# Two product-key expert layers on one core: 112 instead of 96 gathered tokens, and an integer selection

## The chip, the cores and the metric

The kernel runs on one core of a Trainium2 chip. The metric is device time in microseconds (us), the median of three runs. Engines are named as in the profile: PE (matrix multiply), DVE (vector), ACT (activation), POOL and SP. In this layer POOL and SP do nothing but start DMA transfers.

## The reference

The program is two transformer-like blocks, one after the other, on 256 tokens of 1024 features in float32. Each ends in a product-key expert layer (PEER), which is what the change touches:

```python
q = (xb @ w_q).reshape(T, 8, 2, 128)
s = einsum('thid,hikd->thik', q, sub_keys)             # 8 heads x 2 x 128 scores
sv, si = top_k(s, 16)
cand = sv[..., 0, :, None] + sv[..., 1, None, :]       # 16x16 sums per head
cidx = si[..., 0, :, None] * 128 + si[..., 1, None, :]
cs, ci = top_k(cand, 16)
eidx = take_along_axis(cidx, ci)                       # 16 experts of 16384 per head
gate = softmax(cs)
act = gelu(einsum('td,thkd->thk', xb, u[eidx]))
out = einsum('thk,thkd->td', gate * act, v[eidx])
```

So each token needs 128 rows of `u` and 128 rows of `v`, chosen by its own scores.

## The kernel before

`peer_layer` (from L959) computes this in two ways at once.

- **Dense tokens** (160 of 256). All 16384 experts are computed, in 128 blocks of 128. `up(e)` (L1123) multiplies block e of `u` with the 160 tokens, ACT applies the gelu (`geld`, L1233 and L1235). From block 52 on, the gates are spread by one-hot products in groups of 4 tokens: `one_hots` on DVE (L1470), `weigh_hots` on ACT (L1243), `group` on PE (L1140), `evict` on ACT (L1251), `multiply` and `weigh` on DVE (L1479, L1487). Then `down(e)` (L1148) multiplies the 128 blocks of `v`. Each matmul has 160 columns, and each block is 8 matmuls, which the profile counts as 16, since a float32 matmul is issued as two.
- **Gathered tokens** (96 of 256). Their 96 x 128 expert rows are fetched by 96 indirect DMAs on POOL (L1075), each 128 rows of 8 KB (`u` and `v` side by side), into four buffers `expert_rows`. For each such fetch, a *pair*, DVE takes a dot product with the tokens (L1356), ACT makes the coefficient (L1257, L1259), and DVE adds the weighted rows to `pair_sum` (L1363). The 32 partitions beyond the 96 help with the remaining indices, in three turns of 32 pairs.

The `u` and `v` blocks (512 KB each) pass through `ring`, 8 slots of 512 KB that SP refills in a fixed order as PE frees them (L182, `refill`). 12 of the 128 `u` blocks ("ahead") do not pass through it: SP loads them during the query projections into the part of `expert_coef` that is not yet in use, for e = 0, 4, ..., 44.

The order of the pairs is written out by hand. The expert choice of tokens 0 to 127 (`select(0)`) must be complete before the first fetch: `listed` releases POOL. 12 pairs lie between the steps of `select(1)` on DVE, 38 between the groups of the up stage (one for every two blocks), and 46 beside the down stage. There POOL waits for PE's progress as well, so that the fetches do not crowd out the ring:

```python
if p > late + BUFFERS:
    pool.wait_ge(k.w_used.sem, k.w_used.at(11 * (p - late - BUFFERS) // 4))
```

`w_used` counts finished `down` blocks. The selection looks the expert numbers up in float32 (L1442 to L1450): for each of 8 x 16 chosen places it compares the place with 54 candidate positions, multiplies by the candidates' codes and sums. That scratch lies in `work`, which still holds the queries, so `select(0)` first waits for the last scores (`scored` at 8).

Of the kernel before, what the change touches and what calls it, by code (L numbers as in the profile page):

```python
# [16 lines left out]
I32 = mybir.dt.int32  # L17
# [29 lines left out]
GATHERED = 96  # L47
DENSE = TOK - GATHERED
GATES_FROM = 52
EARLY_PAIRS = 12  # L50
PAIR_FROM, PAIR_STEP = 15, 3
EXP_AFTER = (5, 43)
CHOICE_AFTER = (20, 53)
# [11 lines left out]
AHEAD, AHEAD_STEP = 12, 4  # L65
AHEAD_UPS = tuple(AHEAD_STEP * i for i in range(AHEAD))
# [66 lines left out]
NCONST = 6 * P + 2  # L133
# [822 lines left out]
def peer_layer(k, layer, gelu, gate, gain, shift, out=None):  # L956
# [5 lines left out]
    NP = GATHERED  # L962
# [12 lines left out]
    pairs_in = lambda e: range(EARLY_PAIRS + max(0, e - GATES_FROM) // 2, EARLY_PAIRS + max(0, e + 1 - GATES_FROM) // 2)  # L975
    pair_after = lambda e: [p for p in range(EARLY_PAIRS) if PAIR_FROM + PAIR_STEP * p == e] + list(pairs_in(e))
    late = EARLY_PAIRS + (NB - GATES_FROM) // 2

    with ExitStack() as ctx:
# [8 lines left out]
        whole = sb("picked_int", [P, P], I32)  # L988
        htok = sb("h_tokens", [P, D])
# [7 lines left out]
        extra = sb("extra_sum", [GATHERED, D])  # L997
# [15 lines left out]
        def ahead_tile(i):  # L1013

            return flat[:, i * D:(i + 1) * D]

        assert all(e * DENSE <= i * D and e < GATES_FROM for i, e in enumerate(AHEAD_UPS))
# [3 lines left out]
        top, posf, tot = above(PH, PK), above(PH, PK), above(2, PH)  # L1021
        qt = work[:, :].rearrange("p (c t) -> p c t", t=TOK)
        hot = work[:, 0:PH // 2 * PK * NCAND].rearrange("p (h k n) -> p h k n", h=PH // 2, k=PK)
        hots = work[:, :].rearrange("p (a b q n) -> p a b q n", a=2, b=BUF, q=GROUP)
        first, second = hots[:, 0, :, :, :], hots[:, 1, :, :, :]
        assert low[0] >= AHEAD * D
# [9 lines left out]
        front, back = slice(0, GATHERED), slice(GATHERED, TOK)  # L1036
# [12 lines left out]
        with nc.Block() as block:  # L1049
# [30 lines left out]
            def _(pe):  # L1080
# [30 lines left out]
                def up(e):  # L1111
# [10 lines left out]
                    for kk in range(KD):  # L1122
                        ins = nc.tensor.matmul(k.bank[e % 4][:, 0:DENSE], w[:, kk, :], k.h[:, kk, GATHERED:TOK],  # L1123
                                               start=kk == 0, stop=kk == KD - 1)
                    ins.then_inc(k.pre.sem, 1)

                def choice(tt):

                    pe.wait_ge(k.chosen.sem, k.chosen.at(tt + 1))
                    pe.wait_ge(k.copied.sem, k.copied.at(tt + 2))  # L1130
# [27 lines left out]
                def flip_gathered():  # L1158
                    pe.wait_ge(k.summed.sem, k.summed.at(1))
                    for n in range(2):  # L1160
                        for i in range(4):
                            ins = nc.tensor.transpose(k.bank[n][:, i * P:i * P + GATHERED],
                                                      acc[T, (4 * n + i) * P:(4 * n + i + 1) * P], k.const[T, 0:GATHERED])
                        ins.then_inc(k.flipped.sem, 1)
# [34 lines left out]
                for n in range(2):  # L1199
# [3 lines left out]
                    ins.then_inc(k.flipped.sem, 1)  # L1203
                for e in range(2, NB):
# [16 lines left out]
            def _(act):  # L1221
# [16 lines left out]
                def weigh_hots(g):  # L1238

                    act.wait_ge(k.hots.sem, k.hots.at(g + 1))  # L1240
                    for q in range(GROUP):
                        t = GATHERED + g * GROUP + q
# [19 lines left out]
                for tt in range(TT):  # L1262
# [8 lines left out]
                    for n in range(4 * tt, 4 * tt + 4):  # L1271
                        scores(n)
                for n in range(2):
                    act.wait_ge(k.flipped.sem, k.flipped.at(n + 1))
                    nc.scalar.activation(htok[T, n * 512:(n + 1) * 512], k.bank[6 + n][T, :], ACT.Copy)\
                        .then_inc(k.copied.sem, 1)
                for e in range(NB):
# [44 lines left out]
                rooted(root1[:, front], k.bank[2][:, 0:GATHERED]).then_inc(k.rooted.sem, 1)  # L1322
# [1292 lines left out]
```

## Time and profile before

| | us |
|---|---|
| median of 3 runs (1995.86 to 1997.77) | 1996.8 |
| the profiled execution's own time | 1996.52 |
| its span | 1994.7 |
| expert layer 1: first `up` to last `down` | 365.3 to 973.7 |
| expert layer 2: first `up` to last `down` | 1381.3 to 1985.2 |

Busy shares over the span: PE 96%, PE weight load 90%, DVE 63%, ACT 24%, POOL 18%. The trace moved 604.92 MB by DMA, a mean of 303 GB/s. In the windows below, the DMA share can pass 1, because packets of two queues overlap on an engine; `idle before` is the time that an engine stood still before an instruction, and after the arrow stands what ended it.

### The profile page before, as it was taken

How to read it: one execution, taken by the hardware profiler on the slowest of the kernel's cores; microseconds unless marked ns; L12 is line 12 of the kernel's file. 1: busy time of each engine (PE TensorE's matmuls, PEld its weight loads, DVE VectorE, ACT ScalarE, POOL GpSimd, SP SyncE). 2: the span in 40 equal slices, each digit the busy share in tenths (PEclk: the TensorE clock that was granted, in tenths of full speed). 3: DMA queues.
4: the chain of work that ended last, by engine and by line, in shares of the span. 5: the costliest groups of instructions: out<-in, count | busy, mean ns of one | idle time of the engine just before them, and what ended most of it. 6: DMA issues, size and time to landing. Idle time of an engine off the chain costs nothing. (4 is left out here: it accounts for less than half of the span.)

```text
span 1994.7 us, 32912 instructions
## 1 busy us (share of the span) xinstructions
PE 1915.8 (96%) x12937; PEld 1796.1 (90%) x12937; DVE 1265.6 (63%) x2827; ACT 471.2 (24%) x1646; POOL 351.1 (18%) x304
## 2 busy tenths in 40 slices
PE   7989999999999999999899988999999999999998
PEld 5877779999999999999888566899999999999998
DVE  6358323898788844444499974218997888644443
ACT  3013312223544300001211023012224444100001
POOL 0100000022323311111000730000222323311120
PEclk9989999999999999999999998999999999999999
DMA  8962249798999999999443120378899999999995
GB/s 312 422 267 85 91 173 360 256 380 319 399 394 385 404 415 413 414 414 413 160 144 140 64 95 1 106 269 332 335 334 367 397 388 400 410 413 414 414 414 218
DMA packets 123354, 604.92 MB, mean 303 GB/s; under 512 B 14588, under 2 KB 16796, under 8 KB 83136
## 3 DMA queue, kind: packets, MB, share of 16 engines
q1 hardware_dynamic: 90832, 379.62, 49.4%
q0 software_dynamic: 30800, 222.07, 27.8%
q8 instruction: 103, 1.69, 0.3%
q10 hardware_dynamic: 1568, 1.12, 0.2%
q14 instruction: 51, 0.42, 0.1%
HBM read 600.14 MB, written 2.62 MB: 302 GB/s over the span
## 5 line engine op out<-in xcount | busy, mean ns | idle before, releaser
L1148 PE MATMUL bank<-expert_coef,ring 128*128 128x160 f32 x4096 | 560.8, 299 | 6.3 <-DMA ring<-in_uv 3.2
L1148 PEld LDWEIGHTS bank<-expert_coef,ring 128*128 128x128 f32 x4096 | 556.9, 190 | 9.5 <-DMA ring<-in_uv 5.8
L1123 PE MATMUL bank<-h,ring 128*128 128x160 f32 x3712 | 521.7, 299 | 0.0
L1123 PEld LDWEIGHTS bank<-h,ring 128*128 128x128 f32 x3712 | 508.1, 190 | 0.0
L1075 POOL DMA_INDIRECT expert_rows<-in_uv,pair_index x192 | 275.8, 1436 | 1274.5 <-DVEq L1504 469.5
L1356 DVE CUSTOM_DVE_ANT_0 expert_rows<-expert_rows,h_tokens 128x1024 f32<-128x1024 f32 x192 | 234.6, 1222 | 226.9 <-DMA expert_rows<-in_uv,pair_index 226.8
L1363 DVE SCALAR_TENSOR_TENSOR pair_sum<-expert_rows,pair_coef,pair_sum 128x1024 f32<-128x1024 f32 x192 | 246.3, 1283 | 57.1 <-ACT pair_coef L1259 55.7
L1257 ACT ACTIVATE pair_act<-pair_dot 128x1 f32<-128x1 f32 x192 | 38.8, 202 | 516.9 <-DVE pair_dot L1356 516.6
L1090 PE MATMUL bank<-h,ring 128*128 128x128 f32 x1024 | 119.2, 280 | 6.1 <-ACT h L1266 3.8
L1090 PEld LDWEIGHTS bank<-h,ring 128*128 128x128 f32 x1024 | 118.7, 196 | 7.0 <-issue 7.0
L1235 ACT ACTIVATE expert_coef<-bank 128x160 f32<-128x160 f32 (+28 forms) x254 | 65.7, 261 | 157.0 <-PE bank L1123 156.9
L1243 ACT ACTIVATE work<-work,choice 128x128 f32<-128x128 f32 x320 | 102.0, 406 | 0.0
L1470 DVE TENSOR_TENSOR work<-const,choice 128x1024 f32<-128x1024 f32 x80 | 97.2, 1220 | 0.4 <-DVE picked L1462 0.4
L1140 PE MATMUL bank<-work 128*128 128x128 f32 x640 | 84.8, 275 | 5.5 <-ACT work L1243 5.5
L1140 PEld LDWEIGHTS bank<-work 128*128 128x128 f32 x640 | 79.3, 191 | 6.4 <-ACT work L1243 6.4
L1649 PE MATMUL bank<-h,ring 128*128 128x272 f32 (+1 forms) x320 | 73.4, 393 | 7.0 <-PEq L1049 7.0
L1649 PEld LDWEIGHTS bank<-h,ring 128*128 128x128 f32 x320 | 61.8, 193 | 18.5 <-issue 7.2
L1233 ACT ACTIVATE expert_act<-bank 128x4 f32<-128x4 f32 (+24 forms) x150 | 35.7, 238 | 166.1 <-PE bank L1123 164.4
L392 PE MATMUL bank<-h,ring 128*128 128x256 f32 x320 | 72.0, 387 | 2.5 <-issue 2.5
L392 PEld LDWEIGHTS bank<-h,ring 128*128 128x128 f32 x320 | 61.4, 193 | 13.6 <-issue 5.2
L1479 DVE TENSOR_TENSOR expert_coef<-bank,expert_coef 128x212 f32<-128x212 f32 (+19 forms) x80 | 42.3, 528 | 48.1 <-ACT expert_coef L1251 48.1
L1930 POOL TENSOR_TENSOR mixed<-s_z,s_rot 128x256 f32<-128x256 f32 x64 | 49.0, 785 | 99.9 <-DVE s_z L1904 99.9
(385 smaller groups left out, 2013.1 us busy)
## 6 DMA issues: line engine op xcount, KB each, us to landing
ring<-in_uv SPq DMA_DIRECT2D x256, 512.0 KB, 13.7
ring<-in_ut SPq DMA_DIRECT2D x232, 512.0 KB, 7.1
ring<-in_dense SPq DMA_DIRECT2D x96, 1024.0 KB, 4.9
ada<-in_ada POOLq DMA_DIRECT2D x16, 1024.0 KB, 17.5
expert_coef<-in_ut SPq DMA_DIRECT2D x24, 512.0 KB, 8.4
ada<-in_ada SPq DMA_DIRECT2D x8, 1024.0 KB, 23.5
expert_rows<-in_uv,pair_index POOLq DMA_INDIRECT x192, 9.4
bias_rows<-proj_t POOLq DMA_DIRECT2D x1, 1536.0 KB, 6.5
```

The costliest lines, as they stand in the source:

```text
L392: return nc.tensor.matmul(k.bank[j % BANKS][:, 0:TOK], w[:, kk, (j % 2) * P:(j % 2 + 1) * P], k.h[:, kk, 0:TOK], start=kk == 0, stop=kk == ...
L1075: pool.indirect_dma_start(rows[:, p % BUFFERS, :], None, table, bass.IndirectOffsetOnAxis(pindex[:, p:p + 1], 0))\
L1090: ins = nc.tensor.matmul(k.bank[c % 4][:, 0:P], w[:, kk, (c % 2) * P:(c % 2 + 1) * P], k.h[:, kk, tt * P:(tt + 1) * P], start=kk == 0, sto ...
L1123: ins = nc.tensor.matmul(k.bank[e % 4][:, 0:DENSE], w[:, kk, :], k.h[:, kk, GATHERED:TOK], start=kk == 0, stop=kk == KD - 1)
L1140: ins = nc.tensor.matmul(k.bank[b][:, q * P:(q + 1) * P], second[:, g % BUF, q, :], first[:, g % BUF, q, :], start=True, stop=True)
L1148: ins = nc.tensor.matmul(down_bank(i), w[:, i * P:(i + 1) * P], A[:, e, :], start=e == 0 and i % 3 == 0, stop=e == NB - 1, skip_group_chec ...
L1235: ins = nc.scalar.activation(A[:, e, t:], k.bank[e % 4][:, t:DENSE], gelu)
L1243: ins = nc.scalar.activation(first[:, g % BUF, q, :], first[:, g % BUF, q, :], ACT.Copy, scale=k.choice[:, 2, t:t + 1])
L1356: nc.vector.tensor_tensor_reduce(u, u, htok[:, :], 1.0, 0.0, ALU.mult, ALU.add, dots[:, p:p + 1])\
L1363: nc.vector.scalar_tensor_tensor(acc[:, :], rows[:, p % BUFFERS, D:], pcoef[:, p:p + 1], acc[:, :], ALU.mult, ALU.add).then_inc(k.added.se ...
L1470: nc.vector.tensor_tensor(hots[:, :, g % BUF, :, :], iota.unsqueeze(1).unsqueeze(1).broadcast_to(shape), k.choice[:, 0:2, t:t + GROUP].uns ...
L1649: ins = nc.tensor.matmul(out, left, right, start=kk == 0, stop=kk == KD - 1)
```

## The change

1. `GATHERED` stays 96, and 16 more tokens (`SHARED`) are gathered. Each is spread over 8 partitions, so their 128 experts take 16 more pairs: 112 pairs a layer. Dense matmuls have 144 columns, and there are 36 groups of 4 tokens instead of 40. The shared tokens are copied to all partitions (`hpart`, by 8 more transposes), their indices are rearranged by two small DMAs on ACT, and their sum is folded by a constant matrix at the end.
2. The look-up of expert numbers uses int32: place x 16384, xor with position x 16384 + code, and a minimum. Its scratch for `select(0)` is in `expert_rows`, not in `work`.
3. 18 pairs instead of 12 lie in `select(1)`; in the up stage there are 3 pairs for 5 blocks (44), and 50 beside the down stage. The gates begin at block 54.
4. 10 `u` blocks instead of 12 are loaded ahead, for the blocks 12, 17, ..., 45.

```diff
-GATHERED = 96
-DENSE = TOK - GATHERED
-GATES_FROM = 52
-EARLY_PAIRS = 12
-EXP_AFTER = (5, 43)
+GATHERED, SHARED = 96, 16
+FRONT = GATHERED + SHARED
+DENSE = TOK - FRONT
+PARTS = P // SHARED
+GATES_FROM = 54
+EARLY_PAIRS = 18
+EXP_AFTER = (5, 38)
-AHEAD, AHEAD_STEP = 12, 4
-AHEAD_UPS = tuple(AHEAD_STEP * i for i in range(AHEAD))
+AHEAD_UPS = (12, 17, 21, 24, 27, 31, 35, 38, 41, 45)
-    NP = GATHERED
+    NP = GATHERED + SHARED
...
-    late = EARLY_PAIRS + (NB - GATES_FROM) // 2
+    pairs_by = lambda e: EARLY_PAIRS + 3 * max(0, e - GATES_FROM) // 5
+    late = pairs_by(NB)
...
                     if p > late + BUFFERS:
-                        pool.wait_ge(k.w_used.sem, k.w_used.at(11 * (p - late - BUFFERS) // 4))
+                        pool.wait_ge(k.w_used.sem, k.w_used.at(12 * (p - late - BUFFERS) // 5))
+                    if p == BUFFERS - 1:
+                        pool.wait_ge(k.copied.sem, k.copied.at(4))
+                    if p == GATHERED:
+                        pool.wait_ge(k.shared_dma, 32 * int(layer))
...
-                        ins = nc.tensor.matmul(k.bank[e % 4][:, 0:DENSE], w[:, kk, :], k.h[:, kk, GATHERED:TOK],
+                        ins = nc.tensor.matmul(k.bank[e % 4][:, 0:DENSE], w[:, kk, :], k.h[:, kk, FRONT:TOK],
...
+                nc.scalar.activation(replica.rearrange("p k (q i) -> p k q i", q=SHARED),
+                                     k.h[:, :, GATHERED:FRONT].unsqueeze(3).broadcast_to([P, KD, SHARED, PARTS]), ACT.Copy)\
+                    .then_inc(k.replicated.sem, 1)
...
-                    dve.wait_ge(k.scored.sem, k.scored.at(8))
                     for half in range(2):
-                        for h in range(PH // 2):
-                            ch(nc.vector.tensor_tensor(hot[:, h, :, :], posf[:, 4 * half + h, :].unsqueeze(2).broadcast_to(shape),
-                                                       iota[:, 0:NCAND].unsqueeze(1).broadcast_to(shape), ALU.is_equal))
-                        for h in range(PH // 2):
-                            ch(nc.vector.tensor_tensor(hot[:, h, :, :], hot[:, h, :, :],
-                                                       code[:, 4 * half + h, :].unsqueeze(1).broadcast_to(shape), ALU.mult))
-                        ch.then(nc.vector.tensor_reduce(picked[:, 0, 64 * half:64 * half + 64],
-                                                        hot.rearrange("p h k n -> p (h k) n"), AX.X, ALU.add))
+                        for h in range(0, PH // 2, 2):
+                            ch(nc.vector.tensor_tensor(look[:, h:h + 2, :, :], place[:, heads, :].unsqueeze(3).broadcast_to(shape),
+                                                       coded[:, heads, :].unsqueeze(2).broadcast_to(shape), ALU.bitwise_xor))
+                            early(tt)
+                        ch.then(nc.vector.tensor_reduce(index[:, tt, 64 * half:64 * half + 64],
+                                                        look.rearrange("p h k n -> p (h k) n"), AX.X, ALU.min))
+                        early(tt)
...
-                    for g in groups_after(e - 2):
+                    for g in groups_after(e - 3):
                         multiply(g)
```

What moves is best seen in the order of instructions. First DVE, the end of `select(0)` up to the list that releases POOL. Before:

```order
L1433 TENSOR_TENSOR expert_coef<-expert_coef 128x128
L1442 TENSOR_TENSOR work<-expert_coef,const 128x864 x4
L1447 TENSOR_TENSOR work<-work,expert_coef 128x864 x4
L1450 TENSOR_REDUCE picked<-work 128x64
L1442 TENSOR_TENSOR work<-expert_coef,const 128x864 x4
L1447 TENSOR_TENSOR work<-work,expert_coef 128x864 x4
L1450 TENSOR_REDUCE picked<-work 128x64
L1453 CAST expert_index<-picked 128x128
```

The same place in the changed kernel (its line numbers are those of the changed file):

```order
L1488 TENSOR_TENSOR expert_coef<-expert_coef 128x128
L1498 TENSOR_TENSOR expert_rows<-expert_coef 128x1728 x2
L1502 TENSOR_REDUCE expert_index<-expert_rows 128x64
L1498 TENSOR_TENSOR expert_rows<-expert_coef 128x1728 x2
L1502 TENSOR_REDUCE expert_index<-expert_rows 128x64
L1505 TENSOR_SCALAR picked_int<-expert_index 128x128
```

Sixteen passes of 864 elements became four of 1728, with two reductions as before, and the scratch moved from `work` to `expert_rows`.

The second place is POOL's queue in an expert layer, with what each fetch waits for. Before:

```order
L1075 DMA expert_rows<-in_uv,pair_index 128x2048 [waits listed]
L1075 DMA expert_rows<-in_uv,pair_index 128x2048 x3
L1075 DMA expert_rows<-in_uv,pair_index 128x2048 [waits added] x51
L1075 DMA expert_rows<-in_uv,pair_index 128x2048 [waits w_used,added] x41
```

And in the changed kernel:

```order
L1090 DMA expert_rows<-in_uv,pair_index 128x2048 [waits listed]
L1090 DMA expert_rows<-in_uv,pair_index 128x2048 x2
L1090 DMA expert_rows<-in_uv,pair_index 128x2048 [waits copied]
L1090 DMA expert_rows<-in_uv,pair_index 128x2048 [waits added] x63
L1090 DMA expert_rows<-in_uv,pair_index 128x2048 [waits w_used,added] x29
L1090 DMA expert_rows<-in_uv,pair_index 128x2048 [waits shared_dma,w_used,added]
L1090 DMA expert_rows<-in_uv,pair_index 128x2048 [waits w_used,added] x15
```

Of 112 fetches, 45 are now paced by the down stage (41 of 96 before), and 67 come before that pacing (55 before).

## Rows read from the trace of the kernel before

**Rows 1.** The page, parts 1 and 2: busy shares, then 40 slices.
```profile
PE 1915.8 (96%) x12937; PEld 1796.1 (90%) x12937; DVE 1265.6 (63%) x2827; ACT 471.2 (24%) x1646; POOL 351.1 (18%) x304
...
DMA  8962249798999999999443120378899999999995
```

**Rows 2.** The page, part 5: the groups of this layer.
```profile
L1148 PE MATMUL bank<-expert_coef,ring 128*128 128x160 f32 x4096 | 560.8, 299 | 6.3 <-DMA ring<-in_uv 3.2
...
L1356 DVE CUSTOM_DVE_ANT_0 expert_rows<-expert_rows,h_tokens 128x1024 f32<-128x1024 f32 x192 | 234.6, 1222 | 226.9 <-DMA expert_rows<-in_uv,pair_index 226.8
L1363 DVE SCALAR_TENSOR_TENSOR pair_sum<-expert_rows,pair_coef,pair_sum 128x1024 f32<-128x1024 f32 x192 | 246.3, 1283 | 57.1 <-ACT pair_coef L1259 55.7
...
L1904 DVE TENSOR_TENSOR_SCAN s_z<-s_radius,s_tin 128x272 f32<-128x272 f32 x32 | 37.6, 1174 | 0.0
```

**Rows 3.** Windows of layer 1, then layer 2: busy us by engine, PEclk, DMA share, GB/s.
```profile
394.00:480.00 86.00, 86.00 (x636) 86.00 (x635) 82.72 (x269) 20.07 (x68) 21.77 (x15) 1.00 0.94 355
480.00:685.00 205.00, 201.51 (x1537) 200.78 (x1536) 168.48 (x271) 98.12 (x428) 63.22 (x38) 1.00 0.99 387
685.00:930.00 245.00, 242.65 (x1777) 241.58 (x1778) 112.23 (x135) 21.48 (x87) 48.37 (x43) 1.00 1.02 414
...
1403.00:1491.00 88.00, 88.00 (x651) 88.00 (x650) 84.31 (x277) 20.09 (x66) 20.64 (x14) 1.00 0.92 346
1491.00:1699.00 208.00, 205.26 (x1567) 204.78 (x1566) 171.44 (x280) 98.49 (x428) 63.29 (x38) 1.00 0.99 385
1699.00:1949.00 250.00, 247.31 (x1811) 245.91 (x1810) 114.94 (x141) 22.66 (x92) 56.45 (x44) 1.00 1.02 414
```

**Rows 4.** The ring's tile, 720 to 920 us: PE's waits, landing times.
```profile
  DMA ring<-in_uv: 4.0, 6
...
DMA to landing us min/median/max: 12.2/13.8/15.9
```

**Rows 5.** DMA issues and rates: 366 to 394 us; 1350 to 1375 us; 50 to 75 us.
```profile
ring<-in_ut SPq DMA_DIRECT2D x10, 512.0 KB, 3.3
...
DMA packets 1819, 10.22 MB, mean 409 GB/s; under 512 B 201, under 2 KB 201, under 8 KB 947
...
DMA packets 1449, 10.58 MB, mean 423 GB/s; under 512 B 159, under 2 KB 159, under 8 KB 159
```

**Rows 6.** PE in order of time: start, us, engine, line, operation, idle before.
```profile
367.51 2.34 PE L1123 MATMUL bank<-h,ring 128*128 128x160 f32 x16
369.69 1.04 PE L1201 MATMUL bank<-const,h 128*96 128x128 f32 x8
...
483.45 1.16 PE L1140 MATMUL bank<-work 128*128 128x128 f32 x8 [1.56 <-ACT work L1243]
...
964.98 8.89 PE L1148 MATMUL bank<-expert_coef,ring 128*128 128x160 f32 x64
973.70 4.51 PE L1155 MATMUL bank<-work,ones 128*128 128x160 f32 x32
```

**Rows 7.** DVE in order of time: the first selection and the first pair.
```profile
332.29 3.20 DVE L1384 MAX8 expert_coef<-expert_coef 128x8 f32<-128x128 f32 x16 [30.63 <-ACT expert_coef L1224]
...
365.54 3.96 DVE L1442 TENSOR_TENSOR work<-expert_coef,const 128x864 f32<-128x864 f32 x4 [4.15 <-PE bank L1102]
369.54 3.96 DVE L1447 TENSOR_TENSOR work<-work,expert_coef 128x864 f32<-128x864 f32 x4
373.54 3.75 DVE L1450 TENSOR_REDUCE picked<-work 128x64 f32<-128x3456 f32 x1
...
389.11 0.23 DVE L1453 CAST expert_index<-picked 128x128 int32<-128x128 f32 x1
...
390.98 0.29 DVE L1462 TENSOR_TENSOR picked<-picked,expert_coef 128x128 f32<-128x128 f32 x1
...
396.87 0.91 DVE L1349 MEMSET pair_sum<- 128x1024 f32 x1 [0.35 <-DVE expert_coef L1384]
397.81 0.93 DVE L1350 COPY h_tokens<-h_tokens 32x1024 f32<-32x1024 f32 x1
...
400.67 0.08 DVE L1356 DVE_READ_ACCUMULATOR2_ANT pair_dot<- 128x1 f32 x1
```

**Rows 8.** POOL in order of time: first and last fetch of layer 1.
```profile
393.43 1.02 POOL L1075 DMA_INDIRECT expert_rows<-in_uv,pair_index  x1 [276.51 <-DVEq L1504]
...
933.08 0.94 POOL L1075 DMA_INDIRECT expert_rows<-in_uv,pair_index  x1 [3.41 <-PE bank L1148]
```

**Rows 9.** ACT in order of time: the copies that `copied` counts.
```profile
370.32 1.08 ACT L1275 ACTIVATE h_tokens<-bank 96x512 f32<-96x512 f32 x2 [4.19 <-PE bank L1201]
```

More of the change, by code:

```diff
@@ L1013, in ahead_tile @@
         def ahead_tile(i):
-            return flat[:, i * D:(i + 1) * D]
-        assert all(e * DENSE <= i * D and e < GATES_FROM for i, e in enumerate(AHEAD_UPS))
+            at = low[0] - (AHEAD - i) * D
+            return flat[:, at:at + D]
         s = above(TT, NC2, NKEYS)
@@ L1203, in _ @@
                     ins.then_inc(k.flipped.sem, 1)
+                for n in range(2):
+                    for i in range(4):
+                        if n == i == 0:
+                            pe.wait_ge(k.replicated.sem, k.replicated.at(1))
+                        ins = nc.tensor.transpose(k.bank[4 + n][:, i * P:(i + 1) * P], replica[:, 4 * n + i, :], k.const[:, C_ID])
+                    ins.then_inc(k.flipped.sem, 1)
                 for e in range(2, NB):
@@ L1275, in _ @@
                     nc.scalar.activation(htok[T, n * 512:(n + 1) * 512], k.bank[6 + n][T, :], ACT.Copy)\
+                        .then_inc(k.copied.sem, 1)
+                for n in range(2):
+                    act.wait_ge(k.flipped.sem, k.flipped.at(n + 3))
+                    nc.scalar.activation(hpart[:, n * 512:(n + 1) * 512], k.bank[4 + n][:, :], ACT.Copy)\
                         .then_inc(k.copied.sem, 1)
@@ L1374, in pair, with early @@
                     dot(p)
-                def early(p, tt):
-                    if tt == 1:
+                spots = iter(range(EARLY_PAIRS))
+                def early(tt):
+                    p = next(spots, None) if tt == 1 else None
+                    if p is not None:
                         pair(p)
@@ L1453, in select @@
-                    ch.then(nc.vector.tensor_copy(index[:, tt, :], picked[:, 0, :]))
+                        look = looked[tt]
+                        for h in range(0, PH // 2, 2):
+                            shape = [P, 2, PK, NCAND]
+                            heads = slice(PH // 2 * half + h, PH // 2 * half + h + 2)
+                            ch(nc.vector.tensor_tensor(look[:, h:h + 2, :, :], place[:, heads, :].unsqueeze(3).broadcast_to(shape),
+                                                       coded[:, heads, :].unsqueeze(2).broadcast_to(shape), ALU.bitwise_xor))
+                            early(tt)
@@ L1507, in _ @@
                 select(1)
+                for p in spots:
+                    pair(p)
                 for g in groups_after(GATES_FROM) + groups_after(GATES_FROM + 1):
@@ L1600, in peer_layer @@
         sig.advance(NP)
-    for sig in (k.listed, k.summed):
+    for sig in (k.listed, k.summed, k.replicated):
         sig.advance(1)
```

129 lines of the change are left out of this document (78 added, 51 removed).

## The prediction, made before the changed kernel was run

> **What bounds the kernel now.** I read the page first: PE is busy 96% of the span, and the DMA digits are 9 nearly throughout both expert layers [rows 1]. Two resources at their end at once is the case in which a shift from one to the other must be priced on both. So I took windows by stage next [rows 3]. Early in a layer (394 to 480 us) the DMAs move 355 GB/s, in the up stage 387, in the down stage 414, with a share of 1.02; layer 2 gives 346, 385 and 414. PE is busy in all of them. Is 414 what the kernel asks for or what the DMAs can give? It asks for this: from the 6th late pair on, POOL releases one fetch (1.049 MB) for 11/4 down blocks (0.524 MB each). A block takes 2.18 us (from 367.51 to 369.69, [rows 6]), so 1.049 + 2.75 x 0.524 = 2.49 MB in 6.0 us, or 415 GB/s. The landing times tell the rest. A ring block lands 3.3 us after its issue where the DMAs are slack [rows 5], and 13.8 us after it in the down stage, always between 12.2 and 15.9, and PE waits for the ring 6 times [rows 4]; all its waits before down products come to only 6.3 us in the two layers [rows 2]. With 8 slots of 2.18 us the lead is 17.4 us, so most of it is used up. A queue that neither drains nor grows in 200 us means that the supply is the demand within a per cent. I take 414 GB/s as the cap. PE bounds, and the DMAs stand right behind it.
>
> **The change, part by part, for one layer.** I follow one clock: when is the last fetch issued, and what is left then? In layer 1 that was at 933.1 us [rows 8], at 112 of 128 down blocks (11 x 41 // 4), and the last down block ended at 973.7 [rows 6]. After the change it comes at 108 blocks (12 x 45 // 5).
>
> *PE's saving.* Eight 128-column products (L1201) take 0.87 us, 0.109 per instruction, against 2.18/16 = 0.136 with 160 columns [rows 6]: the cost goes with the columns, and 144 columns take 1.96 us a block. 256 blocks x 0.22 = 56 us a layer, and 4 groups fewer another 3.5. If PE were alone, this would be the gain.
>
> *What the DMAs are asked for.* In the up stage now 3 fetches and 5 blocks, 5.77 MB, in 5 x 1.96 us plus 2.4 groups of 0.87, that is 11.9 us: 485 GB/s. In the down stage one fetch for 2.4 blocks, 2.31 MB in 4.70 us: 491 GB/s. Both are beyond 414. PE will wait for the ring, and most of the 56 us is not had. The clock is then set by bytes at 414 GB/s, a fetch 2.53 us and a block 1.27:
> - 16 more fetches: +40.5 us.
> - 4 down blocks fewer before the last fetch: -5.1.
> - Ring blocks left when the fetches begin. Before: 12.5 blocks were done at 393.4 (28.1 us after the first began, less 0.87 for the transposes), 4 of them ahead, so 116 - 8.5 = 107.5 up blocks. After: 7.6 are done at 382 and none is ahead, so 118 - 7.6 = 110.4. Three more: +3.8.
> - Fetches begin earlier. The look-up took from 365.54 to 389.11, twice 3.96 + 3.96 + 3.75 and the gaps [rows 7]. Now it is four xors of 1728 elements and two reductions. The trace has no xor and no int32 operation of this size. From below, a large elementwise pass must cost something, and at half the row of 864 elements per element it would be 1.0 us; from above, the dearest DVE pass per element is the scan, 1174 ns for 272 [rows 2], which would be 7.5 us for 1728. I take the nearest row, twice 864 elements: 2.0 to 2.1 us. The minimum I take as the sum, 3.75, with the same bounds per element. 4 x 2.1 + 2 x 3.75 = 15.9 against 23.5, and 0.4 us for making the codes: -7.2. The scratch no longer waits for the last scores, 4.15 us [rows 7]. Together -11.4 (at the bounds -15.6 and +10).
> - The idle DMA time that the further fetches fill. 86 us at 355 and 205 us at 387 GB/s are 86 x (1 - 355/414) + 205 x (1 - 387/414) = 12.3 + 13.4 = 25.7 us; layer 2 gives 29 with 3 us that lie before its first fetch. -26.
> - What stays idle after. The first rows must arrive, and at block 54 PE meets DVE. DVE needs from 382: select(1) 47.6 us (the first one ran from 332.29 to 391.3 with 4.15 of waiting, 54.8, less 7.2 [rows 7]), 18 pairs of 1.22 + 0.08 + 1.28 = 46.4 [rows 2, 7], the first clearing and copy 1.8, two one-hots 2.4, in all 98.2, so 480.2, and ACT 1.3 more; PE could be there at 473. PE waits about 8 us where it waited 1.56 [rows 6], and with a full ring the DMAs then have only fetches to do. Between 0 and 12 us; I take +5.
>
> The sum is +6.8 us. The tail behind it is 20 blocks x 1.96 = 39.2 us instead of 16 x 2.18 = 34.9: +4.3. A layer becomes 11.1 us longer, two 22.2.
>
> The rest costs nearly nothing. 8 more transposes are 0.87 us of PE in each layer, hidden once the bytes decide. The two ACT DMAs move 8 KB each at block 22, and POOL needs them only at pair 96. The fourth fetch waits for `copied` at 4, the last of four copies by ACT, of which the two there are now end at 371.4 [rows 9]; two more of 0.55 us are done 8 us before `listed`. Fetch 96 waits for a DMA done hundreds of us earlier. `multiply` one block later gives slack. 10 blocks ahead instead of 12 spare the queries 1 MB, in which PE did not wait; they are counted above. DVE's work in the up stage rises from 168 us [rows 3] by 6 pairs (15.5) and falls by 4 groups (7) to about 177 of 205: it does not bind while the DMAs do.
>
> From the profiled execution's own 1996.5 us (span 1994.7 and 1.8 around it) the sum is 2018.7; the median of the runs shown is 0.3 higher. I predict 2019 us.
>
> *A rule weighed.* The rows show 414 GB/s for the mix and 423 for 8 KB rows alone [rows 3, 5]. The Trainium skill, "DMA: Bandwidth & Descriptors", section Specifications, puts the fabric's ceiling at 435 GB/s and the HBM limit of a core at about 358. The second is contradicted by the 414 here, as its note on a core that streams alone allows. By the first the 228 MB between first and last fetch of a layer (worked out under the rivals) would take an estimated 27 us less than at 414, and a layer would become 11 - 27 = -16 us: an estimated 1965 us. That is the far end of the first rival below, whose own price is worked out from rows.
>
> **The rivals.**
> - *The DMAs can give more when more is queued.* For it: 423 GB/s at 50 to 75 us [rows 5], and 346 to 387 earlier in the layer at a share near 1, so that a share near 1 is no proof of a cap. Against it: 13.8 us landing and 6 waits of PE at 414 [rows 4]. Price: the bytes between first and last fetch (218 ring blocks less some 5 already there, and 110.5 fetches: 228 MB) take 551 us at 414, 539 at 423, 530 at 430. A layer changes by 11 - 12 = -1 or 11 - 21 = -10 us: 1995 or 1977. I name 1985 for it. It decides from a rate of 422 in the down stage.
> - *The fetches are hidden altogether.* PE's 56 + 3.5 us come back, less 0.9 for the transposes and about 22 for waits on DVE between block 54 and the end of the up stage: 1996.5 - 2 x 37 = 1923. Against it stand the 485 and 491 GB/s.
> - *The early phase jams* (slower than forecast). With 4 buffers and 18 pairs in select(1), a fetch that shares the DMAs with the ring lands late, DVE stands, ACT waits at block 38 for DVE's shifted scores (43 before), PE stops four banks later, the ring is full and the DMAs idle. A stretch of selection (2.1 us) and a pair (2.58) make 4.7 us; if a fetch takes 6.1, 18 of them put block 54 off by 25 us, of which I count half as lost to the DMAs: 12 more a layer, 2043.
> - *The xor is as dear as the scan.* Fetches start at 403: 21 us more a layer, 2061.
> - *Neither side wins.* At a rate near 421 the saved PE time pays for the bytes just so, and less than 0.2% changes.
>
> **How the numbers follow.** What a measurement of this kernel can tell from no change is about 0.2%, 4 us. The forecast, bytes at 410 to 417 GB/s, holds 2005 to 2035 and gets 0.58; the jam 0.15; the dear xor 0.03; the rate near 421 0.07; a rate above that 0.13; all hidden 0.04. Slower is 0.76, the same 0.07, faster 0.17. For the 8 in 10 the range takes in the rate near 421 and the upper part of the faster case, and above it the jam: 1988 to 2043.
>
> **What would show it.** Right: 410 GB/s or more in every window from 400 to 930 us; ring blocks of the down stage land after 16 us or more; the ring's share of PE's waits grows from 3.2 us [rows 2] to tens of us; PE stands still some 75 us in each layer (619 us, less 256 x 1.96, 36 x 0.87 and 8 for transposes and sums), most of it for the ring, directly or through DVE's late rows; the 144-column products start 0.1225 us apart; the first fetch is 11 us earlier after the first up block. Each xor shows its price by itself. Wrong: landing times near 10 us with a rate above 420; a PE that still does not wait for the ring; DMA rates under 400 in the down stage, which would mean that pairs or DVE decide; or block 54 reached much later than 120 us after the first up block.

## The result and the profile after

The changed kernel takes **2023.2 us** (median of 4 runs, 2021.0 to 2025.6) against 1997.3 for the kernel before in runs beside it: a ratio of **1.0116** [1.0094, 1.0138]. It is slower by about 26 us by the medians; the forecast was 22 slower. The profiled execution took 2025.6 us with a span of 2023.8, that is 29.1 more than before's.

First the page, parts 1 and 2: busy shares, then 40 slices of the granted clock, of the DMA share and of GB/s.

```profile
PE 1845.4 (91%) x12921; PEld 1696.5 (84%) x12921; DVE 1296.2 (64%) x2857; ACT 465.5 (23%) x1670; POOL 392.8 (19%) x336
...
PEclk9989999999999999999999998999999999999999
DMA  8962249899999999999444120378999999999995
GB/s 315 422 251 84 95 166 359 314 413 415 415 415 415 415 412 415 413 415 399 157 146 144 63 93 1 117 278 320 407 414 416 414 415 415 413 414 413 413 414 205
```

PE's busy time fell by 70 us [rows 1] and the time still rose. The GB/s row says why: in every slice that lies whole between the first and the last fetch of a layer it stands at 407 to 416. By the prediction's working the kernel asks for 485 to 491 GB/s, and it gets 416 at most: that is how a cap looks. The DMA digit is no such proof: it was 9 before as well [rows 1], at 346 to 387 GB/s [rows 3].

The groups of the page's part 5:

```profile
L1163 PE MATMUL bank<-expert_coef,ring 128*128 128x144 f32 x4096 | 525.6, 288 | 70.9 <-DMA ring<-in_uv 68.4
...
L1138 PE MATMUL bank<-h,ring 128*128 128x144 f32 x3776 | 490.4, 288 | 31.2 <-DMA ring<-in_ut 29.2
```

Before down products PE stood 6.3 us [rows 2] and before up products not at all, by this line of the page of before:

```profile
L1123 PE MATMUL bank<-h,ring 128*128 128x160 f32 x3712 | 521.7, 299 | 0.0
```

Now it is 70.9 and 31.2, nearly all for the ring. The windows of layer 1 answer to [rows 3], same columns:

```profile
368.00:387.00 19.00, 19.00 (x160) 19.00 (x159) 15.27 (x21) 10.06 (x19) 0.00 (x0) 1.00 0.86 275
387.00:484.00 97.00, 92.40 (x748) 91.58 (x748) 91.27 (x279) 22.44 (x91) 32.41 (x21) 1.00 1.01 407
484.00:700.00 216.00, 195.36 (x1539) 188.08 (x1538) 185.28 (x292) 91.56 (x415) 79.00 (x48) 1.00 1.02 415
700.00:943.00 243.00, 213.99 (x1658) 205.40 (x1658) 113.90 (x137) 22.39 (x90) 46.23 (x44) 1.00 1.02 412
943.00:990.00 47.00, 46.01 (x382) 45.58 (x381) 14.93 (x40) 7.14 (x22) 0.77 (x1) 1.00 0.73 274
```

355, 387 and 414 GB/s have become 407, 415 and 412. Between the first and the last fetch go 97 x 407 + 216 x 415 + 243 x 412, or 229 MB; 228 were forecast. Of the 622 us in these windows PE's weight loads are busy 549.6 and its products 566.8, so PE stands for 72 or 55 us, by which row is read (the end of a product is modelled and hides a part of each wait). The forecast's own way of counting, 622 less 256 x 1.96, 36 x 0.87 and 8, gives 81. The ring's tile from 720 to 920 us answers to [rows 4]; the last row is the issues from 484 to 700 us (KB each, median us from issue to landing):

```profile
  DMA ring<-in_uv: 52.3, 58
...
DMA to landing us min/median/max: 12.9/15.7/18.5
...
ring<-in_ut SPq DMA_DIRECT2D x65, 512.0 KB, 19.4
```

6 waits have become 58. A slot is asked for again when its block is done, and that next block is wanted seven blocks later. At 414 GB/s a block takes 13.9/5 = 2.8 us in the up stage (5.77 MB for five) and 5.57/2.4 = 2.3 us in the down stage (2.31 MB for 2.4), so seven are 19.5 and 16.2 us. Blocks land after 19.4 and 15.7: PE takes each when it comes. (Before, seven blocks of 2.18 us were 15.3 us, and a block landed after 13.8.)

In order of time PE, DVE, POOL and ACT show the steps one by one (start, us, engine, line, idle before and its end):

```profile
368.29 4.09 PE L1138 MATMUL bank<-h,ring 128*128 128x144 f32 x32
...
483.75 1.16 PE L1155 MATMUL bank<-work 128*128 128x128 f32 x8 [2.93 <-ACT work L1270]
...
969.57 1.88 PE L1182 MATMUL bank<-const,extra_sum 128*128 128x16 f32 x16
...
982.61 8.02 PE L1163 MATMUL bank<-expert_coef,ring 128*128 128x144 f32 x64
990.46 4.10 PE L1170 MATMUL bank<-work,ones 128*128 128x144 f32 x32
```

```profile
364.88 3.83 DVE L1498 TENSOR_TENSOR expert_rows<-expert_coef 128x1728 int32<-128x1728 int32 x2
368.75 3.75 DVE L1502 TENSOR_REDUCE expert_index<-expert_rows 128x64 int32<-128x3456 int32 x1
...
384.02 0.28 DVE L1511 TENSOR_REDUCE expert_coef<-picked 128x8 f32<-128x128 f32 x1 [2.83 <-ACT picked L1321]
```

```profile
387.04 1.02 POOL L1090 DMA_INDIRECT expert_rows<-in_uv,pair_index  x1 [268.33 <-DVEq L1555]
...
942.83 0.94 POOL L1090 DMA_INDIRECT expert_rows<-in_uv,pair_index  x1 [4.94 <-PE bank L1163]
```

```profile
373.82 1.08 ACT L1310 ACTIVATE h_shared<-bank 128x512 f32<-128x512 f32 x2
```

Four down blocks take 7.85 us (982.61 to 990.46), 1.96 each, as forecast. Two xors take 3.83 us, 1.9 each, and the minimum 3.75, both as priced. ACT's fourth copy is done at 374.9, 12 us before the first fetch.

Counted from each layer's first up block, in us (layer 1; layer 2), read from such rows:

| | before | after | change | forecast |
|---|---|---|---|---|
| first fetch | 28.1; 28.1 | 18.8; 18.7 | -9.3; -9.4 | -11.4 |
| last fetch | 567.7; 567.4 | 574.5; 573.5 | +6.8; +6.2 | +6.8 |
| last down block's end | 608.4; 603.9 | 622.2; 616.7 | +13.8; +12.8 | +11.1 |

The layers make 26.6 of the 29.1 us. The rest lies before layer 1: its first up block starts at 368.3 instead of 365.3 (the first row of [rows 6] is its second block). That start lay between 364.2 and 369.9 in the traces of this study, and in a second trace of the changed kernel at 365.9, so I put it down to no edit.

### The profile page after: what moved, and what is told of

It is laid out like the page before. It is cut to its first block and busy times, and to the rows that moved or that the text cites. A ratio compares the mean times of both kernels' runs of the same rounds, so it can differ in the third digit from the quotient of the medians.

```text
span 2023.8 us, 32991 instructions
## 1 busy us (share of the span) xinstructions
PE 1845.4 (91%) x12921; PEld 1696.5 (84%) x12921; DVE 1296.2 (64%) x2857; ACT 465.5 (23%) x1670; POOL 392.8 (19%) x336
## 3 DMA queue, kind: packets, MB, share of 16 engines
q10 hardware_dynamic: 2144, 1.16, 0.3%
## 5 line engine op out<-in xcount | busy, mean ns | idle before, releaser
L1163 PE MATMUL bank<-expert_coef,ring 128*128 128x144 f32 x4096 | 525.6, 288 | 70.9 <-DMA ring<-in_uv 68.4
L1163 PEld LDWEIGHTS bank<-expert_coef,ring 128*128 128x128 f32 x4096 | 506.9, 190 | 89.0 <-DMA ring<-in_uv 83.2
L1090 POOL DMA_INDIRECT expert_rows<-in_uv,pair_index x224 | 317.4, 1417 | 1247.6 <-DVE pair_sum L1410 488.8
L1138 PE MATMUL bank<-h,ring 128*128 128x144 f32 x3776 | 490.4, 288 | 31.2 <-DMA ring<-in_ut 29.2
L1138 PEld LDWEIGHTS bank<-h,ring 128*128 128x128 f32 x3776 | 470.1, 190 | 43.0 <-DMA ring<-in_ut 40.0
L1105 PEld LDWEIGHTS bank<-h,ring 128*128 128x128 f32 x1024 | 118.7, 196 | 7.0 <-issue 7.0
L1270 ACT ACTIVATE work<-work,choice 128x128 f32<-128x128 f32 x288 | 92.0, 406 | 0.1
L1521 DVE TENSOR_TENSOR work<-const,choice 128x1024 f32<-128x1024 f32 x72 | 87.5, 1218 | 0.0
L1402 DVE CUSTOM_DVE_ANT_0 expert_rows<-expert_rows,h_shared 128x1024 f32<-128x1024 f32 x32 | 39.3, 1227 | 73.8 <-DMA expert_rows<-in_uv,pair_index 73.7
L1155 PEld LDWEIGHTS bank<-work 128*128 128x128 f32 x576 | 70.1, 191 | 11.3 <-ACT work L1270 9.0
L1699 PEld LDWEIGHTS bank<-h,ring 128*128 128x128 f32 x320 | 62.0, 194 | 18.2 <-issue 6.8
L396 PEld LDWEIGHTS bank<-h,ring 128*128 128x128 f32 x320 | 61.5, 193 | 13.7 <-issue 5.3
L1260 ACT ACTIVATE expert_act<-bank 128x8 f32<-128x8 f32 (+35 forms) x146 | 33.2, 228 | 162.3 <-PE bank L1138 162.1
L1286 ACT ACTIVATE pair_coef<-pair_act,pair_gate 128x1 f32<-128x1 f32 x224 | 66.1, 295 | 7.3
## 6 DMA issues: line engine op xcount, KB each, us to landing
ring<-in_uv SPq DMA_DIRECT2D x256, 512.0 KB, 15.7
```

The costliest lines, as they stand in the source:

```text
L396: return nc.tensor.matmul(k.bank[j % BANKS][:, 0:TOK], w[:, kk, (j % 2) * P:(j % 2 + 1) * P], k.h[:, kk, 0:TOK], start=kk == 0, stop=kk == ...
L1090: pool.indirect_dma_start(rows[:, p % BUFFERS, :], None, table, bass.IndirectOffsetOnAxis(pindex[:, p:p + 1], 0))\
L1105: ins = nc.tensor.matmul(k.bank[c % 4][:, 0:P], w[:, kk, (c % 2) * P:(c % 2 + 1) * P], k.h[:, kk, tt * P:(tt + 1) * P], start=kk == 0, sto ...
L1155: ins = nc.tensor.matmul(k.bank[b][:, q * P:(q + 1) * P], second[:, g % BUF, q, :], first[:, g % BUF, q, :], start=True, stop=True)
L1163: ins = nc.tensor.matmul(down_bank(i), w[:, i * P:(i + 1) * P], A[:, e, :], start=e == 0 and i % 3 == 0, stop=e == NB - 1, skip_group_chec ...
L1270: ins = nc.scalar.activation(first[:, g % BUF, q, :], first[:, g % BUF, q, :], ACT.Copy, scale=k.choice[:, 2, t:t + 1])
```

## The experiments

The theory: the DMAs give 414 GB/s, the change asks for 485 to 491, so the bytes of 16 more fetches are paid in full and PE's saving is mostly lost. Rivals: the cost of a fetch lies in its instruction or its pairs on DVE and not in bytes; the early phase decides; the look-up was what held the kernel. Each ratio is to the kernel before on the same chip. "Last fetch" and "end" count from the layer's first up block, as above.

**Are the bytes what costs? (half rows in the last 16 pairs)**

```diff
-                    pool.indirect_dma_start(rows[:, p % BUFFERS, :], None, table,
+                    wide = 2 * D if p < GATHERED else D
+                    src = table if p < GATHERED else table.rearrange("e (a d) -> (e a) d", a=2)
+                    pool.indirect_dma_start(rows[:, p % BUFFERS, 0:wide], None, src,
```

> The changed kernel, but the 16 added fetches of a layer bring 4 KB rows instead of 8 KB (the rows are others, so the output of the 16 shared tokens is left wrong); DVE, ACT and PE do exactly the same. Theory, bytes at 414 GB/s set the clock: 8.4 MB less a layer is 20.3 us less, 2023 - 40 = 1983 us, DMA still at 410 or more, PE still waiting for the ring. Rival, the number of pairs or DVE's chain decides: no change, 2023. A size between would mean that part of the loss is not bytes.

Measured: 1996.1 us where 1983 was expected, ratio 0.9985 [0.9965, 1.0004]. The end lies 14.8 and 13.4 us a layer earlier than in the changed kernel, not 20.3. The last stretch of layer 1 in windows, and two of POOL's fetches there:

```profile
683.00:790.00 107.00, 90.50 (x702) 86.83 (x702) 57.00 (x69) 10.73 (x44) 25.28 (x20) 1.00 1.02 414
790.00:925.00 135.00, 128.46 (x1033) 126.71 (x1033) 67.95 (x80) 12.68 (x51) 30.18 (x26) 1.00 1.01 400
...
858.46 1.53 POOL L1092 DMA_INDIRECT expert_rows<-in_uv,pair_index  x1 [2.55 <-PE bank L1165]
...
915.64 1.21 POOL L1092 DMA_INDIRECT expert_rows<-in_uv,pair_index  x1 [4.94 <-PE bank L1165]
```

With half rows, a fetch and its 2.4 blocks are 1.78 MB in 4.70 us: a demand of 379 GB/s, below 414. PE sets the pace there (128.5 of 135 us busy), and a fetch costs its 2.4 blocks, 4.70 us (from 858.46 to 915.64 there are 12 fetches, 4.77 us each), where at the cap it cost 2.31 MB, 5.57. So 16 x 0.87 = 13.9 us is what halving can save when the halves stand together, and that is what came. By the words of the expectation a size between would speak for a loss that is not all bytes. The account by PE's pace was worked out after the run; the next one tests it.

**The same bytes saved where demand stays above the cap (every third late fetch halved)**

```diff
-                    pool.indirect_dma_start(rows[:, p % BUFFERS, :], None, table,
+                    half = p >= late and (p - late) % 3 == 0
+                    wide = D if half else 2 * D
+                    src = table.rearrange("e (a d) -> (e a) d", a=2) if half else table
+                    pool.indirect_dma_start(rows[:, p % BUFFERS, 0:wide], None, src,
```

> The changed kernel with 17 of its 50 late fetches, every third, bringing 4 KB rows (others than the right ones; those tokens come out wrong). Halving the last 16 fetches in a row gave 13 to 15 us a layer and not the 20.3 of their bytes. If that was because a fetch of 0.52 MB for 12/5 blocks asks only for 379 GB/s, so that PE set the pace there, the same bytes spread out must give all of it: three fetches ask for 6.4 MB in 14.1 us, 453 GB/s, still over 414. 17 x 1.27 = 21.5 us a layer, 43 in all: 1978 to 1984 us. Rival, bytes count only in part wherever they are: 26 to 32 us in all, 1990 to 1997.

The changed kernel, unedited, ran again beside it:

> The changed kernel once more, to stand beside the others of this call on one chip: 2018 to 2026 us, ratio 1.010 to 1.013.

Measured: 1982.8 us, ratio 0.9909 [0.9892, 0.9927], against 2022.2 and 1.0112 [1.0096, 1.0127] for the changed kernel: 39.4 us less, 20.3 and 19.8 by layer. The full price of the bytes would be 43. The down stage still runs at the cap:

```profile
685.00:922.00 237.00, 222.44 (x1740) 214.99 (x1741) 125.98 (x151) 23.89 (x96) 54.20 (x47) 1.00 1.02 412
```

Instructions and pairs are those of the changed kernel, and so is the number of DMA packets (128,539 in both traces); only bytes left it (638.5 MB to 620.7). The rival by which the cost lies elsewhere in a fetch falls.

**The narrow dense part alone (144 columns, 36 groups, no further fetches)**

```diff
+FRONT = 112
-DENSE = TOK - GATHERED
+DENSE = TOK - FRONT
...
-AHEAD, AHEAD_STEP = 12, 4
+AHEAD, AHEAD_STEP = 10, 4
```

> The kernel before with 144 dense columns and 36 groups, and its fetches as they were; tokens 96 to 111 are left out of the expert layers, and 10 blocks are loaded ahead instead of 12. This is PE's saving alone. If PE bounded the kernel before and the DMAs could follow: 59 us a layer less, 1997 - 118 = 1879 us. Theory, 414 GB/s is the cap: only the idle DMA time of the up stage (13 us) and a part of the early one can be used, and 16 blocks of tail are 3.5 us shorter, so some 20 us a layer, 1955 us (1940 to 1970), with the down stage at 412 to 417 GB/s, PE waiting for the ring, and ring blocks landing after 15 us or more.

Measured: 1975.1 us where 1940 to 1970 was expected, ratio 0.9854 [0.9812, 0.9896]; 12.0 and 9.2 us a layer, not 20, of the 59 that PE saves. The windows, then PE's longest wait:

```profile
398.00:488.00 90.00, 79.33 (x638) 78.75 (x637) 87.01 (x274) 19.06 (x72) 22.80 (x16) 0.96 0.95 374
488.00:676.00 188.00, 185.11 (x1485) 181.76 (x1484) 157.46 (x259) 88.50 (x399) 61.95 (x38) 0.99 0.99 399
676.00:928.00 252.00, 229.02 (x1796) 221.98 (x1797) 112.01 (x136) 21.91 (x88) 48.57 (x43) 1.00 1.02 414
```

```profile
486.24 2.08 PE L1141 MATMUL bank<-work 128*128 128x128 f32 x8 [7.38 <-ACT work L1244]
```

Down stage: 414, the cap of before. The idle that could be filled was 25.7 us a layer; 90 x (1 - 374/414) + 188 x (1 - 399/414) = 15.5 are still there, which the expectation had left out. They lie around block 52 (from 520 us on the rate is 414 or more):

```profile
480.00:490.00 10.00, 3.76 (x16) 3.76 (x17) 9.03 (x17) 2.49 (x10) 3.36 (x2) 0.55 0.56 185
490.00:500.00 10.00, 10.00 (x76) 9.64 (x76) 4.75 (x11) 5.25 (x23) 1.68 (x1) 0.94 0.75 266
```

The waits from 395 to 488 us (total, times, longest) say who is late:

```profile
ACT pair_act L1258 <- DVE pair_dot L1357: 56.7, 12, 9.1
DVE expert_rows L1357 <- DMA expert_rows<-in_uv,pair_index: 1.3, 1, 1.3
```

DVE is busy 87 of 90 us and waited for rows once, 1.3 us. ACT waited for DVE's dot products up to 9.1 us at a time; in ACT's order the gelus of the next blocks stand behind each pair's coefficient, so PE, a few blocks on, stood too: 10.7 us in all. The rows came in time; DVE's work is what is late.

**The look-up, alone and taken back**

In the kernel before, the integer look-up alone:

```diff
-                                ch(nc.vector.tensor_tensor(hot[:, h, :, :], posf..., ALU.is_equal))
-                                ch(nc.vector.tensor_tensor(hot[:, h, :, :], hot[:, h, :, :], code..., ALU.mult))
-                        ch.then(nc.vector.tensor_reduce(picked[:, 0, ...], hot..., AX.X, ALU.add))
+                            ch(nc.vector.tensor_tensor(look[:, h:h + 2, :, :], place..., coded..., ALU.bitwise_xor))
+                        ch.then(nc.vector.tensor_reduce(index[:, tt, ...], look..., AX.X, ALU.min))
```

> The kernel before with the integer look-up alone (scratch for the first selection in expert_rows, four xors of 1728 elements and a minimum, no wait for the last scores). Theory: PE bounds this kernel, the fetches begin 9 us earlier and nothing else moves; PE's waits at block 52 were 1.5 to 3 us, so 0 to 2 us a layer: same, 1996 to 2000 us where before is 1999.6. Rival, the selection's time is on the path by itself: 9 to 16 us a layer, 1968 to 1982.

Measured: 2000.7 us, ratio 1.0005 [0.9990, 1.0020]. The first fetch starts 8.9 us earlier and the end hardly moves (608.0; 605.2, before 608.4; 603.9). PE bounds there, and the fetches were already hidden.

```profile
385.00:484.00 99.00, 97.45 (x718) 97.20 (x717) 80.42 (x263) 23.20 (x79) 23.74 (x16) 1.00 0.94 349
```

In the changed kernel, the reverse of that diff:

> The changed kernel with the float look-up of before (scratch in work, wait for the last scores, is_equal, multiply and add); pairs stay at the same number of places. Theory: fetches begin 9 us later, which costs the DMAs 9 x (1 - 275/414) = 3 us, and DVE is 16 us late at block 54, where PE stands with a full ring and the DMAs have fetches alone, 4 to 9 us. 7 to 12 us a layer, 2037 to 2047. Rival, the selection is hidden behind the bytes: 2023.

Measured: 2056.1 us where 2037 to 2047 was expected, ratio 1.0270 [1.0231, 1.0310]; the end lies 14.0 and 14.4 us a layer later, not 7 to 12. The same edit is worth nothing under one bound and about 31 us under the other (1.6% between the two ratios). Its windows, then PE's waits in the whole run (us in total, times, longest) and those of ACT and DVE from 395 to 500 us:

```profile
395.00:485.00 90.00, 81.00 (x640) 80.63 (x639) 88.32 (x273) 19.69 (x76) 28.83 (x19) 0.96 0.98 383
485.00:698.00 213.00, 192.70 (x1490) 186.45 (x1489) 184.22 (x296) 93.56 (x422) 76.81 (x46) 0.98 1.00 403
```

```profile
PE bank L1135 <- ACT expert_coef L1259: 22.2, 6, 6.7
PE bank L1152 <- ACT work L1267: 10.7, 4, 4.3
ACT pair_act L1281 <- DVE pair_dot L1399: 74.8, 18, 13.4
DVE expert_rows L1399 <- DMA expert_rows<-in_uv,pair_index: 0.5, 1, 0.5
```

The windows account for the loss in layer 1: 90 x (1 - 383/414) + 213 x (1 - 403/414) = 12.4 us of idle DMA time where the changed kernel has 1.6, and 9.3 us of later fetches at 275 GB/s are 3.1; together 13.9. The changed kernel has 1.9 us of PE's first kind of wait. This is the jam of my third rival in its effect, but not by the links that I gave it: DVE waited for rows once, 0.5 us, and ACT never waited for shifted scores. With the fetches 9.3 us later and a look-up on DVE that takes 23.6 us instead of 15.3, the dot products come late; ACT waits 13.4 us for the first of them (7.8 in the changed kernel), with the gelus of the next blocks behind it, and PE stands 6.7 us. The faster look-up keeps the changed kernel clear of it.

**Fewer early pairs (12 for 18)**

```diff
-EARLY_PAIRS = 18
+EARLY_PAIRS = 12
...
-                        pool.wait_ge(k.w_used.sem, k.w_used.at(12 * (p - late - BUFFERS) // 5))
+                        pool.wait_ge(k.w_used.sem, k.w_used.at(11 * (p - late - BUFFERS) // 5))
```

> The changed kernel with 12 early pairs instead of 18; the six go to the down stage (56 late, 11/5 blocks each, last fetch at block 112). Theory: the DMAs have less to do before block 54 (some 385 GB/s in place of 407 to 411, 7 us idle), DVE is free earlier and PE does not wait at block 54, and the later last fetch gives 2 to 3 us back: 2 to 7 us a layer slower, 2026 to 2036. Rival, the 18 early pairs jam DVE and cost more than they bring: faster than the changed kernel, under 2018.

Measured: 2046.7 us where 2026 to 2036 was expected, ratio 1.0220 [1.0203, 1.0238]; the end lies 11.3 and 9.7 us a layer later than in the changed kernel.

```profile
389.00:488.00 99.00, 94.59 (x758) 94.18 (x757) 79.80 (x262) 21.25 (x79) 23.62 (x16) 0.98 0.97 371
488.00:685.00 197.00, 182.09 (x1447) 176.01 (x1445) 169.97 (x274) 89.94 (x409) 71.41 (x43) 1.00 0.99 402
```

99 x (1 - 371/414) + 197 x (1 - 402/414) = 16 us of unused DMA time, where the changed kernel has under 2 and 7 were expected. The hole is where DVE has no pair to take: POOL issues one fetch between 455 and 493 us, and the rate there is 298 and then 284 GB/s. Six fetches left a stretch with room in it for one that has none. The 18 pairs are a good part of the change; so many further tokens are the bad one.

**Where is the right split? (104 and 100 tokens)**

```diff
-GATHERED, SHARED = 96, 16
+GATHERED, SHARED = 96, 8
...
-    pairs_by = lambda e: EARLY_PAIRS + 3 * max(0, e - GATES_FROM) // 5
+    pairs_by = lambda e: EARLY_PAIRS + max(0, e - GATES_FROM) // 2
...
-                        pool.wait_ge(k.w_used.sem, k.w_used.at(12 * (p - late - BUFFERS) // 5))
+                        pool.wait_ge(k.w_used.sem, k.w_used.at(5 * (p - late - BUFFERS) // 2))
```

> 104 gathered tokens instead of 112: SHARED = 8, each spread over 16 partitions, 152 dense columns, 104 pairs a layer: 18 early, one for two blocks in the up stage (37), 49 late, one for 5/2 down blocks. Theory of bytes: 8 fetches fewer are -20.3 us, two down blocks more before the last fetch +2.5, tail of 18 blocks at 2.07 us instead of 20 at 1.96 -1.9: a layer 602.5 instead of 622, 1984 us, faster than both. PE's own work is 256 x 2.07 + 38 x 0.87 + 10 = 573 us, so the DMAs still decide. Rival, the cost lies in the handling of the shared tokens and not in the bytes: at or above 2010.

Measured: 1994.5 us, ratio 0.9966 [0.9949, 0.9984]. The layers take 605.3 and 602.4 us, about the 602.5 of the expectation; its 1984 us took both layers of the changed kernel for 622, and the second is 616.7. PE's waits for the ring fell to 31 us in both layers together, and early and up stages run at 406 to 408 GB/s. With 4 instead of 8 (100 tokens, 156 columns, the pace 14/5, and the integer scratch laid over `top_pos`):

> 100 gathered tokens: SHARED = 4, each over 32 partitions, 156 dense columns, 100 pairs (18 early, 37 in the up stage, 45 late at 14/5 blocks each, last fetch at block 112); picked_int shares memory with top_pos. By bytes a layer is 602.5 (104 tokens, measured 602 to 605) less 4 fetches, -10.1, with a tail as long: 593. PE's own work is 256 x 2.12 + 39 x 0.87 + 10 = 587 and 3 to 5 us of waits. So both limits meet at 592 to 596 us: 1972 to 1982 us, faster than before. Rival, PE's waits for DVE and ACT grow when both are tight: 1985 to 1992.

and once more:

> The 100-token kernel again, for its size against before and the changed kernel on one chip: 1978 to 1985 us, ratio 0.989 to 0.994.

Measured: 1981.6 us, ratio 0.9912 [0.9888, 0.9936], and 1982.1, **0.9899 [0.9885, 0.9912]**. It beats both kernels, the one before by 0.9 and 1.0%. In the page of the second run:

```profile
L1163 PE MATMUL bank<-expert_coef,ring 128*128 128x156 f32 x4096 | 550.0, 297 | 11.9 <-DMA ring<-in_uv 8.7
L1138 PE MATMUL bank<-h,ring 128*128 128x156 f32 x3776 | 517.2, 296 | 0.0
```

```profile
388.00:486.00 98.00, 98.00 (x742) 98.00 (x741) 94.25 (x281) 23.78 (x86) 32.31 (x22) 1.00 1.01 404
486.00:681.00 195.00, 191.97 (x1495) 191.46 (x1494) 159.87 (x262) 94.98 (x416) 60.95 (x37) 1.00 1.00 399
681.00:927.00 246.00, 241.26 (x1801) 238.79 (x1801) 113.45 (x136) 21.38 (x86) 48.14 (x42) 1.00 1.02 414
```

PE stands 12 us before down products and never before up products, with the DMAs at 399 to 414 GB/s. So the two limits nearly meet here: the early pairs and the quick look-up fill DMA time that stood idle, and PE's saving from four tokens is about what the bytes allow. That reading is argued from the windows; 96 tokens with both were not run.

**A last fetch at a later block (104 and 112 tokens)**

```diff
-                        pool.wait_ge(k.w_used.sem, k.w_used.at(5 * (p - late - BUFFERS) // 2))
+                        pool.wait_ge(k.w_used.sem, k.w_used.at(13 * (p - late - BUFFERS) // 5))
```

> 104 gathered tokens with 13/5 blocks for a late fetch instead of 5/2: last fetch at block 114, not 110. As for the 112 tokens: +5.1 and 4 x 2.07 = -8.3, 3 us a layer, 1988 us where 5/2 gave 1994.5. Rival, the last sum is too late at block 120: 1994 or more.

> The changed kernel with the late fetches paced at 5/2 down blocks each instead of 12/5, so that the last one is issued at block 112 instead of 108. Theory: the DMAs idle in the tail (232 to 274 GB/s there). Four more blocks before the last fetch cost 5.1 us, four fewer behind it save 4 x 1.96 = 7.8: 2 to 3 us a layer, some 5 us under the changed kernel, ratio 1.009 where it had 1.0116. Rival, the last sum then comes too late for PE at block 120: the same as the changed kernel or slower.

Measured: with 104 tokens 1986.5 us, ratio 0.9943 [0.9924, 0.9961], where the earlier pace gave 0.9966: the intervals overlap, the traces show the end 3.1 and 4.0 us a layer earlier. With 112 tokens (5/2 for 12/5) 2020.2 us, 1.0114 [1.0096, 1.0132] against 1.0112: not told apart, where 1.009 was expected. In the traces the last fetch comes 5.5 and 5.8 us later than in the repeat of the changed kernel, the tail shortens by about 7, and the end moves 1.5 us forward. So the pace is worth little at 112 tokens: what the tail gives, the time before the last fetch mostly takes, since the bytes stay.

## Why the prediction was right, and where its sizes were off

- *414 GB/s is a cap.* Right. With 58 waits of PE for the ring in 200 us the rate stays at 407 to 415 in every stage. The rival "more when more is queued" needed 422. One sign was not met to the letter: blocks of the down stage were to land after 16 us or more and landed after 15.7. By the Trainium skill, "DMA: Bandwidth & Descriptors", section Specifications, the fabric's ceiling is 435 GB/s; this mix of ring blocks and fetches reached 95% of that with PE waiting for it. By that page's ceiling the estimate was 1965 us, by the row 2019; the row was the better guide.
- *16 more fetches cost 40.5 us of DMA time.* Right, and shown by bytes alone: halving 17 late fetches a layer gave back 39.4 us of 43.
- *PE's saving is mostly not had.* Right. The forecast's sum (619 less 256 x 1.96, 36 x 0.87 and 8) makes 78 us of standing and not the 75 written; counted in the same way it was 81, and 72 by the idle of the weight loads.
- *The last fetch comes 6.8 us later.* Measured 6.8 and 6.2, but with two errors that cancel, which is luck. The first fetch is 9.3 to 9.4 and not 11.4 us earlier: once the look-up is short, DVE waits 2.83 us for ACT's exponentials (L1511 above), which earlier came in time. "What is late next" was asked of the scores and not of this. And idle DMA time was over-priced: 5 us were taken, 97 x (1 - 407/414) = 1.6 remain. DVE came to block 54 as forecast (115.5 us after the first up block, 116 forecast), but PE had stood before and came later than assumed, so that their meeting cost 2.93 us, not 8. The bounds beside this term, -15.6 and +10, move the xors alone; with the minimum's they are about -19 and +32. Both passes cost as priced, so nothing hung on it.
- *The tail grows by 4.3 us.* Mis-sized: 7.0 and 6.6. The blocks themselves are as forecast. The rest in layer 1 is the folding of the 16 tokens' partial sums, 16 products at L1182 that take 1.73 us (969.57 to 971.30), which the sum had left out, and a ring wait of 0.87 us where before had 0.46; these are 2.1 of the 2.7 us. With it the forecast of +11.1 a layer became +13.3 on average, 4.4 us in both: nearly the whole distance between 2019 and 2023.
- *The jam.* Not in this kernel, but its price was near: with the float look-up a layer took 14 us longer, where 12 were named. The road was another (above), so that is luck. Rows came in time and DVE did not stand; DVE had too much to do, and ACT waited for its dot products and not for the shifted scores.

What stays open: the 3 us ahead of layer 1 in the one trace; the last 3.6 of the 43 us in the run with every third late fetch halved; and 0.6 us of the longer tail. Taking the 16 fetches out with all else of the change kept was not run.

## What to carry to other kernels

When two engines or queues both stand near their end, work out for each stage what the changed kernel asks of each (bytes by the time PE would take), and let the larger time stand; here 485 to 491 GB/s asked against 414 to be had gave the result within 4 us. The worth of an edit is that of the bound it acts on: the quick look-up was worth 0 in one kernel and 31 us in the next, and saved bytes counted in full only where demand stayed above the cap. If a shift of work overshoots, try a smaller one before taking it back: with the rest of the change kept, a quarter of the tokens gave 1% where all of them lost 1%.

## What the runs showed of the hardware

TensorE's clock fell after stands of 7 us, and in one run after stands of 3. In the run with the narrow dense part PE stood 7.38 us before 486.24 (above); columns: busy us by engine, granted clock, DMA share, GB/s:

```profile
480.00:485.00 5.00, 0.00 (x0) 0.00 (x0) 4.54 (x13) 1.31 (x7) 1.68 (x1) 0.60 0.88 288
485.00:490.00 5.00, 3.76 (x16) 3.76 (x17) 4.48 (x5) 1.18 (x4) 1.68 (x1) 0.50 0.25 82
490.00:495.00 5.00, 5.00 (x36) 4.79 (x36) 0.75 (x4) 2.82 (x12) 0.00 (x0) 0.88 0.82 303
```

The granted clock is 0.50 from 485 to 490, the lower level, 1.2 GHz. The 8 products at 486.24 take 2.08 us where the same 8 take 1.16 in the changed kernel. By 490 to 495 the clock is at 0.88 again. So the wait cost some 2 us more than its length. In the changed kernel the waits of 1.6 us for the ring and of 2.93 us at block 54 did not do this: its windows read 1.00. But the same stand did in another run, that of 112 tokens with a later last fetch. The first row is the changed kernel's second layer, the others are that run's, with the window from 1505 us:

```profile
1511.29 1.16 PE L1155 MATMUL bank<-work 128*128 128x128 f32 x8 [2.92 <-ACT work L1270]
...
1504.29 2.08 PE L1155 MATMUL bank<-work 128*128 128x128 f32 x8 [2.92 <-ACT work L1270]
1505.00:1510.00 5.00, 5.00 (x24) 4.99 (x23) 2.53 (x4) 0.00 (x0) 1.67 (x1) 0.50 1.03 419
```

So the length of a stand alone does not say whether the clock falls. What decides it these runs do not show.

Landing time proved a gauge where the DMA share is none. Ring blocks landed after 3.3 us with slack [rows 5] and after 13.8 with supply and demand equal [rows 4]. With demand above supply they landed after 15.7 and 19.4, which is just when the ring of 8 slots wants them (16.2 and 19.5 us, above). The DMA share read 1.02 at 13.8, 15.7 and 19.4 alike.
